# A state-space layer's front: factors of B in PSUM, row sums in four column tiles, another order on GpSimd and ScalarE

**Trace summary.** One profiled execution on the slowest core, in us unless ns is written; L12 is line 12 of the kernel. 1 busy time (PEld: TensorE's weight loads), 2 busy tenths in 40 slices (PEclk: granted clock), 3 DMA queues, 4 the chain that ended last, 5 costly groups with the idle time before them and its releaser, 6 DMA issues.

```text
span 1159.5 us, 20021 instructions; the slowest of 8 cores (1131.2 to 1159.5 us)
## 1 busy us (share of the span) xinstructions
PE 1031.6 (89%) x8310; PEld 993.7 (86%) x8310; DVE 823.6 (71%) x1174; ACT 478.8 (41%) x690; POOL 389.2 (34%) x309
## 2 busy tenths in 40 slices
PE   4694698999877989999999999899989999899996
PEld 4684588999877989898989898899987887899996
DVE  8888743235679896979787889675346565689775
ACT  4270153223543445353535353554202233466653
POOL 5596820002468455554647362152100000000000
PEclk9885687899989999999999999999997999999998
DMA  6007113122121222121222222311493220587740
GB/s 202 1 17 176 43 37 115 69 74 74 37 73 37 73 74 75 71 102 49 106 73 73 73 74 73 132 49 62 144 310 146 81 103 38 184 291 251 255 146 24
DMA packets 19673, 118.44 MB, mean 102 GB/s; under 512 B 3040, under 2 KB 4960, under 8 KB 6528
## 3 DMA queue, kind: packets, MB, share of 16 engines
q1 hardware_dynamic: 17328, 109.60, 27.7%
q0 software_dynamic: 1104, 6.52, 1.7%
q10 hardware_dynamic: 1152, 1.05, 0.5%
HBM read 114.48 MB, written 2.68 MB: 101 GB/s over the span
## 4 chain that ended last, share of the span: by engine, by line
PE 55%; DVE 14%; issue 8%; DMA 4%; ACT 2%; POOL 2%; DVEq 0%; POOLq 0%; ACTq 0%
PE PS L2670 9%; PE PS L2375 5%; PE PS L2378 5%; PE PS L2376 5%; PE PS L2671 4%; PE PS L2425 4%; DVE WL L1919 3%; PE PS L2426 3%; PE PS L2427 3%; DVE H L1996 3%; DMA SMASK<-c_smask 3%; PE PS L2545 3%; DVE BOP L1980 2%; PE PS L2587 2%; PE PS L2627 2%
## 5 line engine op out<-in xcount | busy, mean ns | idle before, releaser
L2425 PE MATMUL PS<-XBH,WH 128*128 128x322 f32 x448 | 141.7, 316 | 13.1 <-DVE HR L1976 7.8
L2407 PE MATMUL PS<-BOP,WH 128*128 128x322 f32 x392 | 127.0, 324 | 29.1 <-DVE H L1996 24.0
L2426 PE MATMUL PS<-XBL,WH 128*128 128x322 f32 x448 | 140.7, 314 | 0.0
L2427 PE MATMUL PS<-XBH,WL 128*128 128x322 f32 x448 | 140.4, 313 | 0.0
L2409 PE MATMUL PS<-BOP,WL 128*128 128x322 f32 x392 | 124.9, 319 | 0.0
L2408 PE MATMUL PS<-BOP,WH 128*128 128x322 f32 x392 | 124.7, 318 | 0.0
L2407 PEld LDWEIGHTS PS<-BOP,WH 128*128 128x128 f32 x392 | 76.8, 196 | 35.3 <-issue 35.3
L1919 DVE TENSOR_TENSOR WL<-RAW,WH 128x1024 fp32r<-128x1024 f32 x60 | 96.7, 1615 | 7.8 <-ACT WH L1608 7.8
L2425 PEld LDWEIGHTS PS<-XBH,WH 128*128 128x128 f32 x448 | 85.9, 192 | 14.8 <-DVE WL L1919 8.8
L2375 PE MATMUL PS<-XH,WH 128*128 128x322 f32 x288 | 90.7, 321 | 3.4 <-PEq L2720 3.4
L2376 PE MATMUL PS<-XL,WH 128*128 128x322 f32 x288 | 90.6, 320 | 0.0
(11 more groups left out here) (425 smaller groups left out, 2843.4 us busy)
## 6 DMA issues: line engine op xcount, KB each, us to landing
RAW<-w_split SPq DMA_DIRECT2D x46, 1024.0 KB, 4.9
RAW<-w_whole SPq DMA_DIRECT2D x26, 1024.0 KB, 6.7
RING<-w_whole SPq DMA_DIRECT2D x22, 1024.0 KB, 5.8
U<-x_turned SPq DMA_DIRECT2D x4, 1040.0 KB, 13.5
H<-x_cols SPq DMA_DIRECT2D x1, 2576.0 KB, 10.8
MASK<-c_mask POOLq DMA_DIRECT2D x1, 1728.0 KB, 16.2
KC<-cache_k POOLq DMA_DIRECT2D x1, 1152.0 KB, 22.0
VCACHE<-cache_v POOLq DMA_DIRECT2D x1, 1152.0 KB, 27.6
```

What stands on the lines that cost most here:

```text
L2407: mm(out, wh[:, at], bh[:, k], start=(k == 0 and p not in ONTO[DOWN]), stop=False, skip_group_check=True)
L2425: mm(out, wh[:, at], bh[:, k], start=(k == 0 and p not in ONTO[UP]), stop=False, skip_group_check=True)
L2426: mm(out, wh[:, at], bl[:, k], start=False, stop=False, skip_group_check=True)
L2427: ins = mm(out, wl[:, at], bh[:, k], start=False, stop=(k == KT // 2 - 1), skip_group_check=True)
```

**Starting point.**

- time, median of 3 runs: 1150.4 us (1150.03 to 1152.27)
- the profiled execution's own time: 1161.64 us
- its span, slowest core (6): 1159.5 us
- spans of the 8 cores: 1131.2 to 1159.5 us
- busy in the span: PE, DVE, ACT, POOL: 89%, 71%, 41%, 34%
- GpSimd busy between 60 and 90 us: 28.7 of 30 us
- DMA share between 90 and 105 us: 0.91

**Computes.**

```python
def s5_mixer(u, h0, ...):                       # u: rmsnorm(h, norm_mix[0]), 64 groups of 16 channels
    dt = exp(log_dt); lr, li = exp(ar*dt)*cos(ai*dt), exp(ar*dt)*sin(ai*dt)
    zr = ((lr-1)*ar + li*ai) / den; zi = (li*ar - (lr-1)*ai) / den
    bbr = zr*br - zi*bi; bbi = zr*bi + zi*br    # 64 states for each group
    x = einsum(u, bb)                           # then h[t] = lambda * h[t-1] + x[t]
    y = einsum(h_re, c_re) - einsum(h_im, c_im) + d_skip * u
    z = gelu(y) @ w_glu
    return z[..., :D] * sigmoid(z[..., D:])
```

**Modification.** The gain of B is copied to PSUM by ScalarE, and VectorE, not GpSimd, multiplies B with it; the factor z lies in PSUM too. The 64 matmuls of the row sums have 32 output rows each, in four column tiles side by side; their partial sums are copied by ScalarE and added by one more matmul ("norms"). ScalarE and TensorE interleave squares, sums and the first chunks of E in another order, and VectorE scales u ahead of chunk 5 of ET, not of chunk 3. GpSimd's small operations stand ahead of its second chunk of W (chunk 3), and the memset of BBLK behind it; ScalarE's two copies into BBLK come after its increments 4 and 6, not 0 and 2.

```diff
@@ -169,7 +169,7 @@
         self.braw = at("BRAW", [128, 2, NQ, GC], F32, EY_AT)
         self.gb = at("GB", [128, NQ, GC], F32, EY_AT + 4096)
         self.dgr = at("DGR", [32, 2, NQ], F32, XS_AT + 33280)
-        self.blk = at("BLK1", [128, 128], F32, XS_AT + 32768)
+        self.blk = at("BLK1", [128, 160], F32, XS_AT + 32000)
         self.side = at("SIDE", [128, 2], F32, XR_AT + 3840)
         self.ab = at("AB", [128, 2, 2, REST], F32, PW_AT)
         self.first = at("FIRST", [128, 2, REST], F32, XR_AT + 3072)
@@ -181,6 +181,7 @@
         self.lam = at("LAM", [128, 2, 2, NQ], F32, LAM_AT)
         self.sx = at("SX", [128, 2, NQ], F32, SX_AT)
         self.rt = at("RT", [128, 3, UC], F32, SX_AT + 256)
+        self.parts = at("PARTS", [128, UC], F32, WT_AT + 1024)
         self.rsb = at("RSB", [128, UC], F32, WT_AT + 256)
         self.lam_seg = at("LAM_SEG", [128, 2, 2, NQ], F32, SMALL_AT + 1312)
         self.xtmp = at("XTMP", [128, 2, 2, NQ, NSEG], F32, RAW_AT)
@@ -194,7 +195,10 @@
         self.pw_ps = m.ps[:, 0, :].rearrange("p (a t q) -> p a t q", a=2, q=NQ)
         self.neg_ps = m.ps[:, 1, 0:256].rearrange("p (t q) -> p t q", q=NQ)
         self.r_ps = m.ps[:, 2, 0:UC]
-        self.sum_ps = m.ps[:, 3, 0:UC]
+        self.part_ps = m.ps[:, 3, 0:UC]
+        self.sum_ps = m.ps[:, 3, 256:256 + UC]
+        self.g_ps = m.ps[:, 5, :].rearrange("p (q c) -> p q c", c=GC)
+        self.z_ps = m.ps[:, 7, 0:2 * NQ].rearrange("p (i q) -> p i q", i=2)
         self.qa_ps = m.ps[:, 4, :].rearrange("p (q c) -> p q c", c=GC)
         psum = m.ps[:, 0:4, :].rearrange("p b n -> p (b n)")
         width = 2 * (NQ - SCAN_POOL) * NSEG
@@ -251,11 +255,12 @@
         self.x_in = [sig(f"x_in{i}") for i in range(4)]
         (self.ident_in, self.par_in, self.b_in, self.c_in, self.misc_in, self.set0) = (
             sig(n) for n in ("ident_in", "par_in", "b_in", "c_in", "misc_in", "set0"))
-        self.step_v, self.act_v, self.c_kept, self.params, self.pw_made, self.tables, self.gb_made, self.dgm_made = (
-            sig(n) for n in ("step_v", "act_v", "c_kept", "params", "pw_made", "tables", "gb_made", "dgm_made"))
+        self.step_v, self.act_v, self.c_kept, self.params, self.pw_made, self.tables, self.g_kept, self.dgm_made = (
+            sig(n) for n in ("step_v", "act_v", "c_kept", "params", "pw_made", "tables", "g_kept", "dgm_made"))
         self.local, self.k_written, self.t_in = (sig(n) for n in ("local", "k_written", "t_in"))
         self.squared, self.summed, self.root, self.u_made, self.u_pool, self.u_zero, self.b_zero = (
             sig(n) for n in ("squared", "summed", "root", "u_made", "u_pool", "u_zero", "b_zero"))
+        self.parts_kept, self.norms = (sig(n) for n in ("parts_kept", "norms"))
         self.rs_ready, self.r_kept, self.local_pool, self.step_p, self.w_pool = (
             sig(n) for n in ("rs_ready", "r_kept", "local_pool", "step_p", "w_pool"))
         self.et_ready, self.et_turned, self.e_kept = (sig(n) for n in ("et_ready", "et_turned", "e_kept"))
@@ -476,11 +481,6 @@
     def _(pool):
         step = Chain(pool, f.step_p)
         nc.gpsimd.memset(s.u2[:, G * UC:G * UC + 32], 0.0).then_inc(f.u_zero, 1)
-        pool.wait_ge(f.b_in, 32)
-        for i in range(2):
-            gb = nc.gpsimd.tensor_tensor(s.braw[:, i], s.braw[:, i], s.gb[:], ALU.mult)
-        gb.then_inc(f.gb_made, 1)
-
         pool.wait_ge(f.pw_made, 1)
         pool.wait_ge(f.c_kept, 1)
         make_w(nc.gpsimd.tensor_tensor, step, 2, s.wap, s.wbp, f.w_pool)
@@ -488,11 +488,6 @@
         pool.wait_ge(f.r_kept, 1)
         pool.wait_ge(f.x_in[3], 16)
         nc.gpsimd.tensor_tensor(x_groups(3), x_groups(3), bc(s.rsb[:], 1, 16), ALU.mult).then_inc(f.u_pool, 1)
-        make_w(nc.gpsimd.tensor_tensor, step, 3, s.wap, s.wbp, f.w_pool)
-        pool.wait_ge(f.w_pool, 2)
-
-        pool.wait_ge(f.et_turned, 8)
-        nc.gpsimd.memset(s.bblk[:], 0.0).then_inc(f.b_zero, 1)
         pool.wait_ge(f.ident_in, 32)
         pool.wait_ge(f.misc_in, 48)
         nc.gpsimd.tensor_tensor(s.dgr[:, 0, :], s.dgr[:, 0, :], s.dgr[:, 1, :], ALU.mult)
@@ -519,6 +514,11 @@
             nc.gpsimd.tensor_copy(s.lf[:, x, 1, 0], s.ls[:, 1, x + 1])
             ins = nc.gpsimd.tensor_scalar(s.lf[:, x, 1, 1], s.ls[:, 1, x + 1], -1.0, None, ALU.mult)
         ins.then_inc(f.lf_made, 1)
+        make_w(nc.gpsimd.tensor_tensor, step, 3, s.wap, s.wbp, f.w_pool)
+        pool.wait_ge(f.w_pool, 2)
+
+        pool.wait_ge(f.et_turned, 8)
+        nc.gpsimd.memset(s.bblk[:], 0.0).then_inc(f.b_zero, 1)

         pool.wait_ge(f.inc_kept, (SCAN_POOL + 3) // 4)
         pool.wait_ge(f.lam_made, 1)
@@ -543,9 +543,14 @@
                 act.wait_ge(f.summed, k - 1)
             nc.scalar.activation(s.sqx[:, k % 2], x_groups(k), ACT.Square).then_inc(f.squared, 1)

+        def keep_parts():
+
+            act.wait_ge(f.summed, 4)
+            nc.scalar.activation(s.parts[:], s.part_ps, ACT.Copy).then_inc(f.parts_kept, 1)
+
         def root():

-            act.wait_ge(f.summed, 4)
+            act.wait_ge(f.norms, 1)
             nc.scalar.activation(s.rt[:, 0], s.sum_ps, ACT.Sqrt, bias=m.eps[:], scale=1.0 / D).then_inc(f.root, 1)

         def keep_e(ch):
@@ -574,16 +579,20 @@
         nc.scalar.activation(s.rt[:, 1, 0:1], m.eps[:], ACT.Sqrt)
         act.wait_ge(f.c_in, 16)
         nc.scalar.activation(s.cri[:, 1], s.cri[:, 1], ACT.Copy, scale=-1.0).then_inc(f.c_kept, 1)
-        square(0)
+        act.wait_ge(f.b_in, 32)
+        nc.scalar.activation(s.g_ps, s.gb[:], ACT.Copy).then_inc(f.g_kept, 1)
         act.wait_ge(f.pw_made, 1)
         nc.scalar.activation(s.pw_ps, s.pw[:, :, 0:L, :], ACT.Copy).then_inc(f.tables, 1)
         nc.scalar.activation(s.neg_ps, s.pw[:, 1, 0:L, :], ACT.Copy, scale=-1.0).then_inc(f.tables, 1)
-        for k in range(1, 4):
+        for k in range(3):
             square(k)
         keep_e(0)
+        square(3)
+        keep_e(1)
+        keep_parts()
+        keep_e(2)
         root()
-        keep_e(1)
-        for ch in range(2, 8):
+        for ch in range(3, 8):
             keep_e(ch)

         def spread_b(r):
@@ -594,8 +603,8 @@

         for c in range(8):
             keep_increments(c)
-            if c in (0, 2):
-                spread_b(c // 2)
+            if c in (4, 6):
+                spread_b(c // 2 - 2)


         act.wait_ge(f.inc_done, NQ)
@@ -707,15 +716,18 @@
         nc.vector.tensor_tensor(S(2), S(2), S(14), ALU.add)
         nc.vector.tensor_tensor(S(6), S(15), S(6), ALU.subtract)
         power_products(nc.vector.tensor_tensor, step, s.pw, 1, 2, scr)
-        nc.vector.tensor_tensor(S(13), S(2), S(12), ALU.mult)
-        nc.vector.tensor_tensor(S(14), S(6), S(12), ALU.mult)
+        nc.vector.tensor_tensor(s.z_ps[:, 0], S(2), S(12), ALU.mult)
+        nc.vector.tensor_tensor(s.z_ps[:, 1], S(6), S(12), ALU.mult)
         power_sums(nc.vector.tensor_tensor, step, s.pw, 1, 2, scr)
         power_products(nc.vector.tensor_tensor, step, s.pw, 1, 4, scr)
         power_sums(nc.vector.tensor_tensor, step, s.pw, 1, 4, scr).then_inc(f.pw_made, 1)

-        zr, zi = bc(S(13), 2, GC), bc(S(14), 2, GC)
+        zr, zi = (bc(s.z_ps[:, i], 2, GC) for i in range(2))
         qa, qb = s.qa_ps, s.pb[:, 0:512].rearrange("p (q c) -> p q c", c=GC)
-        dve.wait_ge(f.gb_made, 1)
+        dve.wait_ge(f.g_kept, 1)
+        for i in range(2):
+            ins = nc.vector.tensor_tensor(s.braw[:, i], s.braw[:, i], s.g_ps, ALU.mult)
+        step(ins)
         for i, (x, y, op) in enumerate(((0, 1, ALU.subtract), (1, 0, ALU.add))):
             nc.vector.tensor_tensor(qa, s.braw[:, x], zr, ALU.mult)
             step(nc.vector.tensor_tensor(qb, s.braw[:, y], zi, ALU.mult))
@@ -760,7 +772,7 @@
             nc.vector.tensor_tensor(s.stmp[:, 1], tmp[:, 0, 1], tmp[:, 1, 0], ALU.add).then_inc(f.s_state, 1)

         for ch in range(8):
-            if ch == 3:
+            if ch == 5:
                 root_sums()
                 for k in range(X_DVE):
                     dve.wait_ge(f.x_in[k], 16)
@@ -821,9 +833,16 @@
         def sums(k):

             pe.wait_ge(f.squared, k + 1)
-            for j in range(16):
-                mm = nc.tensor.matmul(s.sum_ps, s.blk[:], s.sqx[:, k % 2, j], start=(k == 0 and j == 0), stop=(k == 3 and j == 15))
+            for j in range(4):
+                for x in range(4):
+                    mm = nc.tensor.matmul(s.part_ps[32 * x:32 * x + 32], s.blk[:, 0:32], s.sqx[:, k % 2, 4 * j + x],
+                                          start=(k == 0 and j == 0), stop=(k == 3 and j == 3))
             mm.then_inc(f.summed, 1)
+
+        def norms():
+
+            pe.wait_ge(f.parts_kept, 1)
+            nc.tensor.matmul(s.sum_ps, s.blk[:, 32:160], s.parts[:], start=True, stop=True).then_inc(f.norms, 1)

         def turn_e(ch):

@@ -857,11 +876,15 @@
                                               s.e[:, q, i, 64 * r:64 * r + 64], s.u2_of(2 * q + r, 0, NCH + 1), start=True, stop=True)
```

(14 more changed lines are left out.)

**Effect.** The edit cost 1.4% of the run time.

| | before | changed | ratio, 95% interval |
|---|---|---|---|
| time, median of 6 runs | 1150.4 us | 1166.3 us (1161.7 to 1176.4) | 1.0137 [1.0094, 1.018] |
| the same pair timed again, medians of undisturbed runs (11 of 22; 10 of 11) | 1161.4 us | 1173.2 us | 1.0105 [1.0065, 1.0144] |

The change makes the kernel slower by 1.4% in the first pair (16 us) and by 1.05% in the second. The second pair ran on the chip of the last two experiments; the first four experiments ran on another chip, with runs of the kernel before beside them. There a die, mostly that of cores 0 to 3, often ran at a lower granted clock than the other, so for these four experiments cores 4 to 7 are compared (without one run of the kernel before in which they too were slow) and the steps of the stage, and no ratio is given.

A forecast was written before the change was run, and what follows sets the result against it. The path over K, through DRAM and back as T, was taken to bound the stage; GpSimd's late memset would start K 9 us later, all reaching the end: 1159.5 us, between 1151.5 and 1164.5.

The forecast's parts named there:

- What bounds the stage: Front of the state-space layer: the path over K, DRAM and T ends last; VectorE waits 4.26 us for it.
- What the new front gains: B's factors take 5 us, not 9; norms stay at about 35 us; increments could start some 5 us sooner.
- The turns between the engines: GpSimd beside VectorE's W: most of 12 us lands in GpSimd's path, moving the memset's end from 69 to 79.
- the size of K's delay: Memset ends at about 79 us, ScalarE needs some 6 us more, K starts near 85, 9 us later.
- Behind K: From K's start to the kernel's end: all of the 9 us delay reaches the end.
- The strongest way to the other side: Engines hardly disturb each other, norms at 33 us, memset ends at 67, K at 73.5: 1147.5 us; faster had 0.12.

The follow-up runs named there:

- the last two experiments: Timed side by side: the changed kernel unedited, 1.0105 of the kernel before; the changed kernel with GpSimd's order put back, 0.9958.
- the first four experiments: Changed kernel with GpSimd's order back, 1141.3 us; with memset ahead of W, 1148.3; without VectorE's W, 1151.8; kernel before with new orders alone, 1153.5 (cores 4 to 7).

**Why the prediction had the cause right and the loss too small.**

The changed kernel is slower because ScalarE, which must keep the increments' chunks, stops for 18 us at a memset (of BBLK, from which K is computed) that now stands at the very end of GpSimd's list. TensorE stops with it, the table K of short kernels starts 12.7 us later (87.9 against 75.2 us, as means over the eight cores of the profiled executions, which are also meant by "the mean core" below), its way through DRAM back as T takes about as long as it did, and ScalarE's copy GS, behind which the fix-up goes on, comes 13.1 us later. Of the 12.7 us, the slowing of GpSimd by VectorE's work on W is most: with that work left out K started at 75.6 us. With GpSimd's order alone put back, K started at 68.6 us and the kernel took 0.9958 of the time before, where the changed one took 1.0105 on the same chip. So GpSimd's order costs about 1.5%, and the rest of the change gains 0.4% [0.15, 0.69].

Step by step:

- **What bounds the stage.** The prediction took the path over K, DRAM and T as the one that ends last, and K's start as the question. That held for the change itself: TensorE's wait for T was 15.9 us before and after, and every kernel that moved K moved what follows it. It held less well to the other side. The 4.26 us by which this path was the last in the kernel before were those of the slowest core; on two cores VectorE didn't wait for it at all. With the order put back VectorE's own carry ended last on six of the eight cores, GS came 6.9 us sooner, VectorE's copy behind it 5.8, and 4.9 us of time were gained.
- **What the new front gains.** Forecast: B's factors in about 5 us, the norms where they were, the increments some 5 us sooner. Measured on the slowest cores: B's factors took 5.4 us (10.67 to 16.03), the norms came at 35.35 instead of 36.57, the increments began at 52.7 instead of 58.9 us. The row sums' matmuls were busy 6.1 us and not 16.6.
- **The turns between the engines.** Forecast: most of 12 us of VectorE's W would land in GpSimd's path, 10 us in the sum. Measured on the slowest core: twelve small operations took 11.0 us beside VectorE's W and 2.2 in the kernel before, where they came after it, and the chunk of W after them 15.8 us instead of 13.0, 11.6 us in all. With VectorE's W left out the memset started 12.2 us sooner. The Trainium skill, "SBUF — State Buffer", section "Who interferes with whom", states that a VectorE instruction with two SBUF inputs contends with a GpSimd instruction that reads SBUF, and not with one that only writes. The traces agree: a GpSimd operation of 2.0 us took 3.0 beside such a one of VectorE, VectorE's product beside GpSimd's W fell from 2.68 to 0.68 us when one of its inputs moved to PSUM, and a GpSimd memset beside VectorE's W took 1.81 us, as it does alone.
- **The step that failed: the size of K's delay.** The prediction put the end of the memset at 79 us, K near 85 and the delay at 9 us, and the time at 1159.5 us with a top of 1164.5; K came at 87.9, 12.7 us late, and the time was 1166.3. Three terms were too small. The memset ended at 80.7 us on the mean core: undisturbed it ends at 68.5, as the run without VectorE's W shows and as forecast (69), but the turns cost 12.2 us and not 10, in the first part of GpSimd's chunk of W as well as in the small operations. ScalarE then needed 7.2 us and not 6 for three chunks and two spreads: behind TensorE's 17.9 us of idleness the last chunk of increments took 3.71 us at a granted clock of 0.50 (1.2 GHz), where the seven ahead of it had taken 1.8 each at 1.00 (2.4 GHz), and ScalarE waited 1.79 us for it. And the delay was counted from the slowest core of the profile before, whose K started at 76.45, while the mean core's started at 75.2. These are 1.7, 1.2 and 1.3 us, together (before rounding) 4.1 on top of the 8.6 forecast: 12.7.
- **Behind K.** The prediction carried the delay through unchanged. K itself took 7.8 us from its first to its last matmul instead of 6.7 on the mean core, and the two legs behind it, to T and to GS, together 0.7 us less; that gives the 13.1. The mean granted clock of TensorE between 60 and 85 us was 0.67 of 2.4 GHz in the changed kernel and 0.96 with the order put back, on the slowest core of each.
- **What is left.** The time rose by 16.0 us in the first pair, within [10.8, 20.7], and by about 12 us in the second; the stage accounts for 13.1. Whether anything behind the stage adds to it can't be told from these runs: the two profiled executions of the first pair differ by only 5.2 us (1161.6 and 1166.8), as that of the kernel before took 11 us more than its median, though their stages differ by 13. Nor does any run tell which part of the new front, B's factors, the row sums or the orders on ScalarE, TensorE and VectorE, brings the 0.4%.
- **The strongest way to the other side** was that the two engines hardly disturb each other and the norms come at 33 us, with K at 73.5. The norms came at 35.35. With VectorE's W left out, which is the case without disturbance, K came at 75.6: even then it would not have been sooner than before, since the chain of some 34 us on GpSimd is long enough by itself to use up what the front gains.

**What to carry to other kernels.**

When work is reordered on an engine off the path, ask for each result who waits for it and what else that waiter has to do: here the result was one memset of 1.8 us, the waiter ScalarE, and behind ScalarE stood TensorE. Add up the engine's list from the event that releases it, and price each of its operations beside what the engine that it disturbs is doing at that hour: the same twelve small operations cost 2.2 us in one place and 11.0 in another. Swapping the memset with the chunk of W in front of it alone took the loss away (1148.3 us on cores 4 to 7, against 1148.8 before), which is cheaper to try than to argue.

**What the runs showed of the hardware that was not expected.**

- VectorE and GpSimd, both reading SBUF, took turns nearly one instruction for one, whatever their lengths (twelve small operations of GpSimd went by while VectorE did nine). So the one with short operations lost most: nine of GpSimd's twelve 32-column operations went from 0.2 or 0.3 us to about 1.2, the length of VectorE's operation, three stayed at 0.21, and VectorE's stayed between 1.22 and 1.34. Where both had operations of 1024 columns, both took about 3.0 us.
- Which engine loses depends on which has its short operations while the other has its long ones. With the new orders in the old front, VectorE's 32-column copies took 2.69 us for two behind GpSimd's W, and VectorE's W ended at 87 us instead of 73; K's second block then waited 6.75 us for VectorE and not for GpSimd.
- Four 32-column tiles side by side took 1.96 us for 16 row-sum matmuls at first, when TensorE had been idle and the DMA share was 0.98, and 1.09 us later, when TensorE had been busy and the share was 0.00, against 3.75 us for 16 at full width, also later. The granted clock read 1.00 in all of these stretches; whether the idle engine or the DMA beside it made the first ones slow, no run tells.
